# Row maxima one column unit earlier, and half of the key convolution on ScalarE and GpSimd, in a two-layer hybrid trunk

**Profiler page.** The page is one execution under the profiler, slowest core; times in us unless marked ns, Lnnn a source line. Parts: engine busy times, 40 slices in busy tenths (PEclk is TensorE's granted clock), DMA queues, the critical chain, the costliest instruction groups (busy, mean ns, idle before and its releaser), DMA issues.

```text
span 1412.7 us, 17451 instructions
## 1 busy us (share of the span) xinstructions
PE 1379.9 (98%) x6817; PEld 1147.3 (81%) x6817; DVE 679.9 (48%) x1295; ACT 538.9 (38%) x740; POOL 664.1 (47%) x338
## 2 busy tenths in 40 slices
PE   6999999999999999999999999999999999999998
PEld 5888878888878888888888888777888888888886
DVE  5855467588654455443154556785463122111221
ACT  5413463663533333321241236355354333332112
POOL 3543235345455555445553523525355555555462
PEclk8999999999999999999999999999999999999999
DMA  9832220134176666664342322000133333332231
GB/s 363 286 106 90 61 89 1 60 127 142 56 231 194 196 188 180 189 212 143 124 137 64 120 61 90 30 1 1 60 90 90 97 112 90 90 97 101 88 103 60
DMA packets 181991, 163.19 MB, mean 116 GB/s; under 512 B 16053, under 2 KB 147605, under 8 KB 181909
## 3 DMA queue, kind: packets, MB, share of 16 engines
q1 hardware_dynamic: 180720, 161.83, 36.5%
q10 hardware_dynamic: 1189, 0.25, 0.1%
HBM read 159.96 MB, written 2.10 MB: 115 GB/s over the span
## 4 chain that ended last, share of the span: by engine, by line
PE 79%; issue 7%; POOL 4%; DVE 3%; POOLq 2%; ACT 2%; DMA 1%; ACTq 1%; DVEq 1%; SPq 0%
PE psum L1902 19%; PE psum L1904 19%; PE psum L1903 19%; PE psum L1950 4%; PE psum L1951 4%; PE psum L1953 3%; PE psum L2300 1%; POOLq L684 1%; PE psum L2069 1%; POOL w_lo L597 1%; ACT w_hi L833 1%; POOLq L685 1%; PE psum L1961 1%; POOL mixt L682 1%; POOL sqb L688 1%
## 5 line engine op out<-in xcount | busy, mean ns | idle before, releaser
L597 POOL TENSOR_TENSOR w_lo<-w_raw,w_hi 128x2048 fp32r<-128x2048 f32 x73 | 337.8, 4627 | 421.9 <-ACT w_hi L833 421.7
L833 ACT ACTIVATE w_hi<-w_raw 128x2048 fp32r<-128x2048 f32 (+2 forms) x103 | 190.9, 1854 | 522.3 <-PE psum L1904 413.2
L1902 PE MATMUL psum<-h_hi,w_hi 128*128 128x512 f32 x896 | 353.0, 394 | 2.1 <-POOL w_lo L597 2.1
L1904 PE MATMUL psum<-h_hi,w_lo 128*128 128x512 f32 x896 | 349.0, 390 | 0.0
L1903 PE MATMUL psum<-h_lo,w_hi 128*128 128x512 f32 x896 | 348.9, 389 | 0.0
L1902 PEld LDWEIGHTS psum<-h_hi,w_hi 128*128 128x128 f32 x896 | 168.3, 188 | 35.5 <-POOL w_lo L597 2.3
L1904 PEld LDWEIGHTS psum<-h_hi,w_lo 128*128 128x128 f32 x896 | 168.2, 188 | 35.7
L1903 PEld LDWEIGHTS psum<-h_lo,w_hi 128*128 128x128 f32 x896 | 168.4, 188 | 33.4
L602 POOL TENSOR_TENSOR w_lo<-w_raw,w_hi 128x1792 fp32r<-128x1792 f32 (+2 forms) x28 | 112.4, 4013 | 136.0 <-ACT w_hi L833 136.0
L1902 PE MATMUL psum<-hid_hi,w_hi 128*128 128x512 f32 x384 | 151.9, 396 | 0.0
L1904 PE MATMUL psum<-hid_hi,w_lo 128*128 128x512 f32 x384 | 151.0, 393 | 0.0
(11 more groups left out here) (321 smaller groups left out, 1950.1 us busy)
## 6 DMA issues: line engine op xcount, KB each, us to landing
w_raw<-in_ffn_up SPq DMA_DIRECT2D x88, 512.0 KB, 5.0
a_raw<-in_ada_w SPq DMA_DIRECT2D x56, 512.0 KB, 4.7
w_raw<-in_w_in SPq DMA_DIRECT2D x48, 512.0 KB, 4.5
w_raw<-in_ffn_down SPq DMA_DIRECT2D x32, 512.0 KB, 4.4
w_raw<-in_w_out SPq DMA_DIRECT2D x16, 512.0 KB, 4.4
a_raw<-in_ada_w SPq DMA_DIRECT2D x7, 1024.0 KB, 6.6
w_raw<-in_ffn_down SPq DMA_DIRECT2D x16, 384.0 KB, 3.2
a_mqk<-in_ada_w SPq DMA_DIRECT2D x4, 1024.0 KB, 8.6
```

Source lines behind the costliest of these rows:

```text
L597: g.tensor_tensor(w_lo[:, slot_of(l, u), :], w_raw[:, slot_of(l, u), :], w_hi[:, u % HI, :].bitcast(F32), ALU.subtract).then_inc(s_lo, 1)
L833: s.activation(w_hi[:, u % HI, 0:n], w_raw[:, r, 0:n], ACT.Copy).then_inc(s_hi, 1)
L1902: m(ps, l_hi, r_hi, start=first, stop=False)
L1904: return m(ps, l_lo, r_hi, start=False, stop=last)
```

**Timings so far.**

- time, median of three runs: 1413.54 us (1412.41 to 1420.06)
- profiled execution: 1414.62 us, span 1412.7 us
- TensorE busy, matmuls: 1379.9 us (98%)
- TensorE busy, weight loads: 1147.3 us (81%)
- VectorE busy: 679.9 us (48%)
- GpSimd busy: 664.1 us (47%)
- ScalarE busy: 538.9 us (38%)

**Task.**

```python
mod = c_act @ ada_w[l] + ada_b[l]
h = rms_norm(x, norm1_g[l]) * (1.0 + sc1) + sh1
q, kc, vc, ks, vs, kw, vw, g_att, m_qk, m_v, m_if, m_o = split(h @ w_in)
att = nsa_attention(q, k_cmp, v_cmp, ks, vs, kw, vw, gates, overlap)   # softmaxes with row maxima
mq, mk = split(silu(causal_dwconv(m_qk, m_conv_w, m_conv_b)))          # 4 taps; mk: the key half
hm = mlstm_chunkwise(mq, mk, m_v, m_if[..., :4], m_if[..., 4:])
x = x + g1 * (concat(head_norm(att), head_norm(sigmoid(m_o) * hm)) @ w_out)
h = rms_norm(x, norm2_g[l]) * (1.0 + sc2) + sh2
x = x + g2 * ((silu(causal_dwconv(h @ up_a, conv_w, conv_b)) * (h @ up_v)) @ ffn_down)
```

**Change tried.** The row maxima 0 and 1 move into the third column unit, the others follow earlier, and the compressed outputs share banks 4 and 5. Of the key convolution, chunks 6 and 7 leave VectorE: ScalarE multiplies the raw chunk by a tap's weight after steps 2, 4 and 6 and GpSimd adds the product, tap by tap. ScalarE's six SiLUs of step 13 become four at step 10 and two at step 13. VectorE's gate scan is split over steps 12 and 13, the sums of squares come one step later, and the modulation's loads move one step back.

```diff
@@ -108,7 +108,7 @@
 AIN = 14
 AOUT = 20
 NEXT = 2 * AUNITS - AOUT
-NEXT_LOAD = {n: n + 2 for n in range(1, 22)} | {22: 24, 23: 25, 24: 26, 25: 28, 26: 29, 27: 31}
+NEXT_LOAD = {n: n + 3 for n in range(1, 24)} | {24: 27, 25: 28, 26: 29, 27: 31}
 
 
 def slot_of(l, u):
@@ -322,6 +322,7 @@
         s_gat = sem("s_gat")
         s_S, s_nm, s_ST, s_exp, s_PV = (sem(n) for n in ("s_S", "s_nm", "s_ST", "s_exp", "s_PV"))
         s_nr, s_nrow = sem("s_nr"), sem("s_nrow")
+        s_tap, s_tapd = sem("s_tap"), sem("s_tapd")
         s_mask = sem("s_mask")
         s_qm, s_cut = sem("s_qm"), sem("s_cut")
         s_gated, s_comb, s_asq = sem("s_gated"), sem("s_comb"), sem("s_asq")
@@ -346,8 +347,8 @@
             return bank[2 * i], bank[2 * i + 1]
 
 
-        CONV_AT = {2: (MH, 2), 4: (MH, 1), 6: (MH, 0), 7: (MH + 2, 2), 9: (MH + 2, 1), 10: (MH + 2, 0)}
-        C_BANK = (6, 7, 4, 5)
+        CONV_AT = {2: (MH, 2), 4: (MH, 1), 6: (MH, 0)}
+        C_BANK = (4, 5, 4, 5)
 
         def max_events(m):
 
@@ -700,9 +701,22 @@
                 g.tensor_tensor(pickw[:], pick[:].bitcast(F32).unsqueeze(2).broadcast_to([P, MH, P]),
                                 ones[:, 0:1].unsqueeze(2).broadcast_to([P, MH, P]), ALU.mult).then_inc(s_pick, 1)
                 combine(1)
+
+                def taps(k):
+
+                    sh = MC - 1 - k
+                    for i in range(2):
+                        pool.wait_ge(s_tap, l * 6 + 2 * (2 - k) + i + 1)
+                        y = mqk[:, MH + 2 + i, sh:T]
+                        g.tensor_tensor(y, y, hm[:, i, 0:T - sh], ALU.add)
+                        pool.drain().then_inc(s_tapd, 1)
+
+                taps(2)
                 for b in range(3, NBLK):
                     cut(b)
                     combine(b - 1)
+                    if b < 5:
+                        taps(4 - b)
 
                 def masked(h):
 
@@ -912,7 +926,10 @@
                                  scale=par[:, MW + 3 * KD + c8:MW + 3 * KD + c8 + 1]).then_inc(s_cv1, 1)
 
                 def conv_silu(c8):
-                    act.wait_ge(s_cv2, l * 2 * MH + c8 + 1)
+                    if c8 < MH + 2:
+                        act.wait_ge(s_cv2, l * (MH + 2) + c8 + 1)
+                    else:
+                        act.wait_ge(s_tapd, l * 6 + 4 + c8 - MH - 1)
                     s.activation(mqk[:, c8, :], mqk[:, c8, :], ACT.Silu).then_inc(s_cv3, 1)
 
                 def high_of(j, scale):
@@ -1004,8 +1021,8 @@
                         s.activation(tiny[:], eps[:], ACT.Exp)
 
                 for z, (b, kb) in enumerate(STEPS):
-                    if z == 13:
-                        for c8 in range(2, 2 * MH):
+                    if z in (10, 13):
+                        for c8 in range(2, MH + 2) if z == 10 else range(MH + 2, 2 * MH):
                             conv_silu(c8)
                     if z == 15:
                         high(l, U_OUT + 1)
@@ -1015,6 +1032,14 @@
                     s.activation(pt[:, z % 2], psum[:, 2 * (z % 2):2 * (z % 2) + 2, :], ACT.Exp).then_inc(s_exp, 1)
                     if z >= 1 and z + 1 < NZ and STEPS[z + 1][1] == 0:
                         max_rows(STEPS[z + 1][0])
+                    if z in (2, 4, 6):
+                        k = 3 - z // 2
+                        for i in range(2):
+                            if k < 2:
+                                act.wait_ge(s_tapd, l * 6 + 2 * (1 - k) + i + 1)
+                            c8, sh = MH + 2 + i, MC - 1 - k
+                            s.activation(hm[:, i, 0:T - sh], craw[2 + i][:, 0:T - sh], ACT.Copy,
+                                         scale=par[:, MW + k * KD + c8:MW + k * KD + c8 + 1]).then_inc(s_tap, 1)
                     if z == NZ - 2:
                         act.wait_ge(s_col, l + 1)
                         cols = bank[6][:, 0:TT * (LOW + MH)].rearrange("p (t h) -> p t h", t=TT)
@@ -1600,35 +1625,6 @@
                 gates = gat[:].rearrange("p t (h b) -> p t h b", b=3)
                 v.tensor_tensor(csum[:], csum[:], gates[:, :, :, 0], ALU.mult)
                 dve.drain()
-                for i in range(2):
-                    dve.wait_ge(s_cT, l * TT + 2 * i + 2)
-                    v.tensor_copy(pT[:, 2 * i:2 * i + 2].rearrange("p t g q -> p (t g q)"), bank[4 + i])\
-                        .then_inc(s_cTev, 1)
-                for t in range(TT):
-                    dve.wait_ge(s_cO, l * TT + t + 1)
-                    v.tensor_tensor(mixt[:, t, 0:T].rearrange("p (h d) -> p h d", h=NH),
-                                    bank[C_BANK[t]].rearrange("p (h d) -> p h d", h=NH),
-                                    csum[:, t, :].unsqueeze(2).broadcast_to([P, NH, DH]), ALU.mult)\
-                        .then_inc(s_cev, 1)
-                def gate_scan():
-
-                    dve.wait_ge(s_ln, l + 1)
-                    one = ones[0:MH, 0:1].broadcast_to([MH, T])
-                    v.scalar_tensor_tensor(out=fb, in0=fb, scalar=0.0, in1=fe, op0=ALU.min, op1=ALU.subtract)
-                    dve.drain()
-                    v.tensor_tensor_scan(brow, one, fb, 0.0, ALU.mult, ALU.add)
-                    dve.drain()
-                    v.tensor_tensor(ib, ib, brow, ALU.subtract)
-                    dve.drain()
-                    v.tensor_tensor_scan(fb, one, ib, -3.0e38, ALU.mult, ALU.max)
-                    dve.drain()
-                    v.tensor_tensor(mrow, brow, fb, ALU.add)
-                    v.tensor_scalar(arow[0:MH, :], fb, -1.0, None, ALU.mult)
-                    dve.drain()
-                    v.scalar_tensor_tensor(out=arow[LOW:LOW + MH, :], in0=fb, scalar=-1.0,
-                                           in1=arow[0:MH, :].bitcast(F32), op0=ALU.mult, op1=ALU.subtract)
-                    dve.drain().then_inc(s_rows, 1)
-
                 def maxima(m):
 
                     b, h = MAXES[m]
@@ -1648,7 +1644,47 @@
                         last.then_inc(s_nm, 1)
 
                 dve.wait_ge(s_mask, l + 1)
-                for m in range(WHOLE):
+                for i in range(2):
+                    dve.wait_ge(s_cT, l * TT + 2 * i + 2)
+                    v.tensor_copy(pT[:, 2 * i:2 * i + 2].rearrange("p t g q -> p (t g q)"), bank[4 + i])\
+                        .then_inc(s_cTev, 1)
+                    maxima(i)
+                maxima(2)
+                maxima(3)
+                for t in range(TT):
+                    dve.wait_ge(s_cO, l * TT + t + 1)
+                    v.tensor_tensor(mixt[:, t, 0:T].rearrange("p (h d) -> p h d", h=NH),
+                                    bank[C_BANK[t]].rearrange("p (h d) -> p h d", h=NH),
+                                    csum[:, t, :].unsqueeze(2).broadcast_to([P, NH, DH]), ALU.mult)\
+                        .then_inc(s_cev, 1)
+                    if t == 1:
+                        maxima(4)
+                maxima(5)
+
+                def gate_scan():
+
+                    dve.wait_ge(s_ln, l + 1)
+                    one = ones[0:MH, 0:1].broadcast_to([MH, T])
+                    v.scalar_tensor_tensor(out=fb, in0=fb, scalar=0.0, in1=fe, op0=ALU.min, op1=ALU.subtract)
+                    dve.drain()
+                    v.tensor_tensor_scan(brow, one, fb, 0.0, ALU.mult, ALU.add)
+                    dve.drain()
+                    v.tensor_tensor(ib, ib, brow, ALU.subtract)
+                    dve.drain()
+
+                def gate_rows():
+
+                    one = ones[0:MH, 0:1].broadcast_to([MH, T])
+                    v.tensor_tensor_scan(fb, one, ib, -3.0e38, ALU.mult, ALU.max)
+                    dve.drain()
+                    v.tensor_tensor(mrow, brow, fb, ALU.add)
+                    v.tensor_scalar(arow[0:MH, :], fb, -1.0, None, ALU.mult)
+                    dve.drain()
+                    v.scalar_tensor_tensor(out=arow[LOW:LOW + MH, :], in0=fb, scalar=-1.0,
+                                           in1=arow[0:MH, :].bitcast(F32), op0=ALU.mult, op1=ALU.subtract)
+                    dve.drain().then_inc(s_rows, 1)
+
+                for m in range(6, WHOLE):
                     maxima(m)
 
                 def gated(b):
@@ -1692,10 +1728,13 @@
                         maxima(MAX_B[z])
                     if z in CONV_AT:
                         conv_tap(*CONV_AT[z])
+                    if z == 12:
+                        gate_scan()
                     if z == 13:
-                        gate_scan()
-                    if z == LAST[b] and b >= 1:
-                        squares(b - 1)
+                        gate_rows()
+                    if z - 1 in LAST[1:]:
+                        squares(LAST.index(z - 1) - 1)
+                squares(NBLK - 2)
 
                 def mixer_low(c8):
                     dve.wait_ge(s_mhi, l * KD + c8 + 1)
@@ -2121,7 +2160,9 @@
                     last.then_inc(s_cT, 1)
 
                 def compressed_outputs(t):
-                    pe.wait_ge(s_cTev, l * 2 + (2 if t >= 2 else t // 2 + 1))
```

(22 more changed lines are left out.)

**After the run.** Run time stayed within half a per cent, up by 0.43%.

The changed kernel takes 1419.71 us, median of 20 runs (1417.36 to 1422.82); the kernel before, run beside it, takes 1413.26 us (1410.98 to 1420.06). The ratio is 1.0043, 95% interval 1.0034 to 1.0051: slower by 0.43%. Single runs of every kernel here spread by several microseconds, so kernels are compared by their ratios to the kernel before and by steps inside their traces.

A forecast was written before the change was run, and what follows sets the result against it. TensorE, busy for 98% of the span, was taken as the bound. Per layer -1.0 - 1.5 + 1.5 + 0.5 = -0.5, twice -1.0, and -2.0 at the up projection: -3 us, giving 1410.5 us, range 1405 to 1417.

The forecast's parts named there:

- within 0.5%: Outcome class for the whole kernel's time against the kernel before, given chance 0.79; faster by over 0.5% had 0.14, slower 0.07.
- values held back "by 1 to 2 us": Attention: GpSimd's two additions before the cut delay the sixth and eighth steps' values, part regained later; +1.5 us per layer.
- The adverse case in the prediction: ScalarE and GpSimd, waiting for each other at three steps, stall TensorE 4 us per layer, VectorE's relief unused: about 1420 us.
- VectorE's relief: Attention: six convolution products leave VectorE where it is busy almost throughout and its maxima pace TensorE; -1.5 us per layer.
- the split SiLUs: Attention: SiLUs split into two blocks cost one more pair of table loads; about +0.5 us per layer.
- The earlier maxima: Around the first key scores: VectorE starts row maxima one unit earlier, so TensorE stops waiting for them; -1.0 us per layer.
- The later modulation loads: Layer 0, start of the up projection: should remove most of the one 2.1 us TensorE wait; -2.0 us.

**Why the prediction was wrong.**

The forecast was 1410.5 us, range 1405 to 1417, with "within 0.5%" likeliest; the kernel took 1419.71 us against 1413.26, slower by 0.43% and outside the range. It stayed within 0.5%, but the direction was missed.

**The main cause.** ScalarE writes its products into one scratch buffer per chunk, from which GpSimd adds them to the keys, so ScalarE's second pair of products has to wait for GpSimd's first pair of additions. That wait was put after ScalarE's exponential of step 4 of the twenty attention steps (counted from 0). GpSimd came to the additions late, ScalarE stood 5.12 us, and everything behind it in its order stood too: the exponential of step 5 and the copy of row maxima without which TensorE can't start the key scores of step 6. TensorE stood 4.4 us in each layer, 8.8 in all, and then ran for some ten microseconds at about half its clock. From step 0 to step 9 of the attention a layer took 39.11 and 38.56 us instead of 31.6. With the half convolution back on VectorE these steps took 31.3 us and the kernel 1410.08 (the kernel before in the same runs: 1412.42). With the same products and additions left where they are, and only ScalarE's second and third pair moved behind the exponentials of steps 6 and 8, the kernel took 1411.06 us (ratio to before 1.0000, 0.9978 to 1.0021, against 1.0043, 1.0034 to 1.0051). So it was the place of the wait, not the amount of work, that made most of the loss.

**The step that failed: values held back "by 1 to 2 us".** The prediction saw that GpSimd's chain was full there and that ScalarE would wait for it. It followed the delay to the cut and the values of the sixth and eighth step, took part of it as regained later, and put the cost at 1.5 us per layer. Measured, net of all gains, over steps 0 to 9: 7.5 and 7.0 us. What was left out is the other thing that stands behind ScalarE's wait, the copy of the next block's row maxima. The key scores of step 6 need it, and TensorE reaches those before the values. Nor did the sum hold a price for the clock. With ScalarE's wait left as it was and 18 matmuls added to fill TensorE's idle time, steps 5 to 9 took 14.9 us instead of 18.2 and 17.7, and the kernel 1415.89 us: some 3 us per layer of the loss in these traces are the clock's (by the medians 1.9), the rest the wait itself. The adverse case in the prediction, ScalarE and GpSimd waiting for each other at a price of 4 us per layer and a time of about 1420 us, is the mechanism that came about, at one of the three steps that it named, and 4.4 us is close to its price. That 1419.71 is close to its time is in part luck: wait and clock together made the first steps some 7 us longer per layer, and gains elsewhere, told below, took part of that back.

On the clock, the row of the stretch from 230 to 240 us says 0.55, and a 128x512 matmul lasted 0.63 us there and 0.39 us later; TensorE had stood for 4.38 us just before. The Trainium skill, "TensorE: Matmul & The Clock Gate", section "Part 1: The HAM clock gate", names two levels, 1.2 and 2.4 GHz, and says that activity releases the throttle; the trace agrees, with 0.50 in the stretches inside this span, such as the one below, and 1.00 again after TensorE had been busy without a pause from 232 to 242 us:

```profile
232.00:234.00 2.00, 2.00 (x6) 1.61 (x6) 0.00 (x0) 0.27 (x1) 1.71 (x4) 0.50 0.00 0
```

**VectorE's relief, -1.5, and the split SiLUs, +0.5 us per layer: -1.6 together in the later steps, the parts not shown.** Steps 9 to 19 fell from 35.59 to 33.97 us in both layers, to within 0.03 us in every kernel with the half convolution off VectorE and the SiLUs split, and were back at 35.6 with both undone. That is -1.6 where -1.0 was forecast for the two. The agreement says little for the terms. All of the gain lies where the SiLUs stand: the two steps around step 10 took 6.90 us instead of 7.29, the two around step 13 took 6.54 instead of 7.85, and the other steps from 9 to 19 stayed the same within 0.1 us. The extra pair of table loads came, at 1.28 us each; even so the split, counted as a cost, stands where the time was won, and VectorE's relief shows nowhere by itself: with ScalarE's products moved to later steps, steps 0 to 9 took 33.7 and 32.6 us, more than the 31.3 without the relief. The two were not taken apart.

**The earlier maxima, -1.0 us per layer: mis-sized, -0.3.** With the convolution back on VectorE and the earlier maxima left in (with the other moves), steps 0 to 9 took 31.3 us against 31.6. TensorE's waits for the maxima fell (2.3 us in all before), but it then stood 0.8 us in each layer for ScalarE's copies of the raw chunks: a gain turned into a new wait.

**The later modulation loads, -2.0 us: the wait is gone.** TensorE was busy 7.91 of the ten microseconds from 395 to 405 before, in the row below, and 10.00 after. The loads were not run alone.

```profile
395.00:405.00 10.00, 7.91 (x37) 6.34 (x36) 6.71 (x9) 5.62 (x7) 8.07 (x3) 1.00 0.68 203
```

**The whole.** The attention spans of the two layers, steps 0 to 19, grew by 5.9 and 5.4 us; the load wait gave back 2.1. That makes 9.2, and the two profiled spans differ by 7.1. The other 2.1 us are outside the sum of the prediction: layer 0's attention began 0.8 us later, and the stretch between the two attention spans was 2.9 us shorter beyond the load wait. In that stretch lies the norm before layer 0's feed-forward part, where the granted clock from 340 to 370 us was 0.89 in the profiled execution of the kernel before and 1.00 in that of the changed one. What made the clock fall there is not shown.

**What to carry to other kernels.**

When work is handed from a busy engine to two idle ones, and these pass one buffer back and forth, ask where in each engine's order the second handover is waited for, and list everything that stands behind that wait, not only the instruction that first comes to mind. An engine that is mostly idle can still be the one that must not wait: place its wait where the partner's work has long been done, or give it a second buffer (not tried here). If the engine that bounds the kernel is made to stand, count its clock afterwards as well as the wait.

**What was not expected of the hardware.**

The idle time of 4.38 us was followed by some ten microseconds with the clock at about half, which cost about 3 us more per layer in the profiled executions. The clock also fell to half after shorter waits, and not each time. With only ScalarE's second and third pair of products moved to later steps, a wait of 1.65 us in layer 0 was followed by a short stretch at half, and the same wait in layer 1 was not. With GpSimd's first additions also put behind the cut, the clock fell in both layers (to 0.56 in a stretch of two microseconds), where the longest wait listed for a TensorE matmul in those steps was 1.13 us.

VectorE's convolution product with two operands in SBUF took 0.74 us alone and 1.75 us beside GpSimd's addition, which took 1.49 us there and 1.26 to 1.29 in the other additions of its shape. The Trainium skill, "SBUF — State Buffer", section "Who interferes with whom", says that a VectorE instruction with two SBUF inputs contends with a GpSimd instruction that reads SBUF, and calls the port pair that they share an exclusive lock; the trace agrees, with a delay of 1.0 us for the product, less than one addition. In these kernels, then, work moved from VectorE to GpSimd was not wholly taken off VectorE.
